# The last mixture of a two-block kernel: order of its eight jobs, place of its gather products, and cells of its weight ring

### What is the reference?

```python
def moe_swiglu(h, w_router, w_gate, w_up, w_down):
    logits = jnp.einsum('bsd,de->bse', h.astype(F32), w_router.astype(F32))
    top_val, top_idx = lax.top_k(logits, TOP_K_EXPERTS)
    top_w = jax.nn.softmax(top_val, axis=-1)
    combine = jnp.sum(jax.nn.one_hot(top_idx, N_EXPERTS, dtype=F32) * top_w[..., None], axis=-2)
    out = jnp.zeros_like(h)
    for e in range(N_EXPERTS):
        out = out + combine[..., e:e + 1].astype(h.dtype) * swiglu(h, w_gate[e], w_up[e], w_down[e])
    return out
...
        x = x + gt2 * f
    return rms_norm(x, g_final)
```

### What was edited?

The blocks of the eight jobs become 3, 2, 3, 3, 2, 3, 3, 2, and a table of constants maps ranks to jobs and gives the row offsets. The gather products of the next job, before all behind the sixth gate and up cell of a job's third step, stand in quarters behind the fourth to the seventh. In the last mixture the ring has three cells more: one in a new buffer whose first part is the tile `mlnw`, one in a part of the table of constants that earlier stages used, and one in `rowv` with the first half of the neighbouring tile `late`. They come fourth to sixth in the ring's order; the first of them to be filled waits for the last of the second layer's attention outputs. What lay in `rowv` and `late` for the last job moves to the arena. Cut to its core:

```diff
-FULL_JOBS = 5
-BLOCKS = [3 if j < FULL_JOBS else 2 for j in range(E2)]
-ROWS_AT = [min(j * SLOT_N, 64 * j + 32 * FULL_JOBS) for j in range(E2)]
+BLOCKS = [3, 2, 3, 3, 2, 3, 3, 2]
+RANK_OF_JOB = [sorted(range(E2), key=lambda i: (i > 0, -BLOCKS[i], i)).index(j) for j in range(E2)]
+ROWS_AT = [32 * sum(BLOCKS[:j]) for j in range(E2)]
+CELLS_2 = (3, 4, 5, 9, 10, 11, 6, 7, 8, 0, 1, 2)
...
-                    gu.append([narrow((first + at + k) % NCELL) for k in range(KD)])
+                    gu.append([narrow(CELLS_2[(first + at + k) % len(CELLS_2)]) for k in range(KD)])
...
-                    dn.append([narrow((first + at + k) % NCELL) for k in range(m)])
+                    dn.append([narrow(CELLS_2[(first + at + k) % len(CELLS_2)]) for k in range(m)])
...
+        added_cells = [spare_cell[:, 0:CELL], blob[:, CONST["cs"][0]:CONST["cs"][0] + CELL], row_tiles[:, 0:CELL]]
         cells = ring[:, :, :].rearrange("p s n -> p (s n)").rearrange("p (c n) -> p c n", c=NCELL)
+
+        def cell_at(c):
+            return cells[:, c, :] if c < NCELL else added_cells[c - NCELL]
...
                         for k in range(KD):
+                            if step == 0 and gu[0][k][0] == NCELL:
+                                sp.wait_ge(sem("o_in"), 2 * len(JOBS))
...
-                                if k == 5 and c == final and job + 1 < jobs:
-                                    if s:
+                                if 3 <= k < 7 and c == final and job + 1 < jobs:
+                                    if k == 3:
                                         pe.wait_ge(sem("moe2_actT"), BLOCKS_BEFORE[s])
-                                    gather(job + 1, x0)
-                                    gathered += 1
+                                    gather(job + 1, x0, range(2 * k - 6, 2 * k - 4))
+                                    gathered += k == 6
...
-                v.tensor_tensor(at_rank, bc(rank.unsqueeze(1), P, E2, E2), bc(iota[:, 0:E2].unsqueeze(2), P, E2, E2), ALU.is_equal)
+                v.tensor_tensor(at_rank, bc(rank.unsqueeze(1), P, E2, E2), bc(const("rank_of_job").unsqueeze(2), P, E2, E2), ALU.is_equal)
```

More of the change, by code:

```diff
@@ L49 @@
 for _n, _w in (("ident", P), ("ones", P), ("strips", 20), ("tneg", NT), ("cs", NT * P), ("ss", NT * P), ("ict", NT * P),
-               ("ist", NT * P), ("ccsc", 2 * P), ("cl", NT * P), ("sl", NT * P), ("causal", NT * T),
-               ("upto", NT * T), ("from", NT * T), ("negsel", 2 * NH), ("gsel", P), ("inv", 12), ("zero", 8), ("quarter", 4), ("eps", 1), ("order", 8)):
+               ("ist", NT * P), ("ccsc", 2 * P), ("cl", NT * P), ("sl", NT * P), ("from", NT * T), ("causal", NT * T),
+               ("upto", NT * T), ("negsel", 2 * NH), ("gsel", P), ("inv", 12), ("zero", 8), ("quarter", 4), ("eps", 1), ("order", 8), ("rank_of_job", 8), ("rows_at", 8)):
     CONST[_n] = (_at, _w)
@@ L189, in shape_constants @@
     put("order", np.tile(np.array([8192.0] + [-float(e) for e in range(1, E2)], np.float32), (P, 1)))
+    put("rank_of_job", np.tile(np.array(RANK_OF_JOB, np.float32), (P, 1)))
+    put("rows_at", np.tile(np.array(ROWS_AT, np.float32) - 1.0, (P, 1)))
     put("quarter", (np.arange(P)[:, None] // 32 == np.arange(4)).astype(np.float32))
@@ L281, in unit_plan @@
     n = len(RELEASES)
-    used = [max(at[4 * c:4 * c + 4]) for c in range(NCELL)]
+    used = [max(at[4 * c:4 * c + 4]) for c in range(NCELL)] + [0] * (len(CELLS_2) - NCELL)
+    cfull += [3 * loads for loads in quads[0:len(CELLS_2) - NCELL]]
     def narrow(cell):
@@ L300, in unit_plan @@
         if name == "moe2":
-            first, at, gu, dn = 3 * (wide % NS), 0, [], []
+            assert CELLS_2[0] == 3 * (wide % NS)
+            first, at, gu, dn = 0, 0, [], []
             for s in range(len(STEPS) + 1):
                 if s and (s - 1) % 3 == 0:
-                    first, at = (first + KD) % NCELL if s == 1 else first, 0
+                    first, at = KD if s == 1 else first, 0
                 if s < len(STEPS):
-                    gu.append([narrow((first + at + k) % NCELL) for k in range(KD)])
+                    gu.append([narrow(CELLS_2[(first + at + k) % len(CELLS_2)]) for k in range(KD)])
                     at += KD
@@ L413, in build @@
         hT = sb("hT", [P, KD, T])
-        late = sb("late", [P, 2 * D])
+        row_tiles = sb("row_tiles", [P, 2 * DBR + 2 * D])
+        rowv, late = row_tiles[:, 0:2 * DBR], row_tiles[:, 2 * DBR:2 * DBR + 2 * D]
+        spare_cell = sb("spare_cell", [P, CELL])
         grow = sb("grow", [P, 2, D])
         arena = sb("arena", [P, ARENA])
-        rowv = sb("rowv", [P, 2 * DBR])
-        mlnw = sb("mlnw", [P, DBR])
+        mlnw = spare_cell[:, 0:DBR]
         subln = sb("subln", [P, 2, HD])
@@ L498, in build @@
         quads = ring[:, :, :].rearrange("p s n -> p (s n)").rearrange("p (s n) -> p s n", s=4)
-        cell_full = [sem(f"cell{c}_full") for c in range(NCELL)]
+        cell_full = [sem(f"cell{c}_full") for c in range(NCELL)] + quad_full[0:len(CELLS_2) - NCELL]
+        added_cells = [spare_cell[:, 0:CELL], blob[:, CONST["cs"][0]:CONST["cs"][0] + CELL], row_tiles[:, 0:CELL]]
         cells = ring[:, :, :].rearrange("p s n -> p (s n)").rearrange("p (c n) -> p c n", c=NCELL)
+        def cell_at(c):
+            return cells[:, c, :] if c < NCELL else added_cells[c - NCELL]
         DMA1 = 16
@@ L529, in build @@
         last_sel = h_flat[:, 0:NT * last_n * P].rearrange("p (b n) -> p b n", b=NT)
-        last_selT = late[:, 0:last_n * T].rearrange("p (t n) -> p t n", t=last_n)
-        last_y, strip_gate = rowv[:, 0:last_n * 256].rearrange("p (t n) -> p t n", t=last_n), rowv[:, 768:1024]
+        last_selT = region(R_MG + 768, last_n, T)
+        last_y, strip_gate = region(R_MG + 768 + last_n * T, last_n, 256), region(R_MG + 768 + 2 * last_n * T, 256)
         def piece_bank(n):
@@ L605, in cell_in @@
                 sp.wait_ge(used, free)
-                sp.dma_start(cells[:, cell, 0:n], src).then_inc(cell_full[cell], 16)
+                sp.dma_start(cell_at(cell)[:, 0:n], src).then_inc(cell_full[cell], 16)
             def moe1_cells():
@@ L1447, in gate_up @@
                     pe.wait_ge(cell_full[cell], count)
-                    w = cells[:, cell, 0:8 * n].rearrange("p (b q c) -> p q b c", q=4, c=32)
+                    w = cell_at(cell)[:, 0:8 * n].rearrange("p (b q c) -> p q b c", q=4, c=32)
                     for t_ in range(blocks):
@@ L1463, in down @@
                                 last = mm(ps[32 * q:32 * q + 32, bank + t_ // 2, (t_ % 2) * 256:(t_ % 2 + 1) * 256],
-                                          rows[:, t_, o:o + 32], cells[:, cell, r * D + q * 256:r * D + (q + 1) * 256],
+                                          rows[:, t_, o:o + 32], cell_at(cell)[:, r * D + q * 256:r * D + (q + 1) * 256],
                                           start=opens and r == 0 and t_ % 2 == 0,
@@ L1467, in down, with gather @@
                     last.then_inc(used, 1)
-                def gather(j, x0):
+                def gather(j, x0, ks=range(KD)):
                     n = 32 * BLOCKS[j]
                     pe.wait_ge(sem("moe2_sel"), j + 1 if j + 1 < jobs else jobs + NT)
-                    for k in range(KD):
+                    for k in ks:
                         dst = ps[:, x0 + k // 4, (k % 4) * SLOT_N:(k % 4) * SLOT_N + n]
@@ L1476, in gather @@
                             last = mm_strips(dst, xn2[:, b, k * P:(k + 1) * P], sel[:, b, 0:n], start=b == 0, stop=b == NT - 1)
+                    if ks[-1] + 1 < KD:
+                        return
                     if j == jobs - 1:
@@ L1557, in large @@
                 def large():
-                    none = [0] * NCELL
+                    none = [0] * len(CELLS_2)
                     large_weights()
@@ L1562, in large @@
                     n = len(WIDTHS)
-                    per = [sum(e[0] == c for s in range(n) for e in gu[s + 1] + dn[s]) for c in range(NCELL)]
+                    per = [sum(e[0] == c for s in range(n) for e in gu[s + 1] + dn[s]) for c in range(len(CELLS_2))]
                     with pe.Fori(0, jobs - 1) as j:
@@ L2920, in order_experts @@
             def order_experts():
-                v.tensor_scalar(rank, rank, 1.0, None, ALU.add)
-                fence()
-                v.tensor_tensor(at_rank, bc(rank.unsqueeze(1), P, E2, E2), bc(iota[:, 0:E2].unsqueeze(2), P, E2, E2), ALU.is_equal)
+                v.tensor_tensor(at_rank, bc(rank.unsqueeze(1), P, E2, E2), bc(const("rank_of_job").unsqueeze(2), P, E2, E2), ALU.is_equal)
                 v.tensor_scalar(key, iota[:, 0:E2], -1.0, None, ALU.add)
@@ L3148, in index @@
                     hot = [hot2[:, 0], hot2[:, 1]]
[L3149 to L3155, removed]
+                    v.tensor_tensor(pos[:, :, 0:jobs], slots2, bc(const("rows_at").unsqueeze(1), P, NT, jobs), ALU.add)
                     fence()
```

### Where does the old version spend its time?

How to read it: one execution, slowest core, us unless ns; L and a number is a source line. 1 busy time by engine, 2 the same in 40 slices (tenths; PEclk the granted TensorE clock), 3 DMA queues, 4 the chain that set the end, 5 groups by cost and what they waited for, 6 DMA issues and landing times.

```text
span 1839.3 us, 34892 instructions
## 1 busy us (share of the span) xinstructions
PE 1734.9 (94%) x15210; PEld 1041.4 (57%) x15210; DVE 660.7 (36%) x1557; ACT 284.9 (15%) x662; POOL 13.5 (1%) x23
## 2 busy tenths in 40 slices
PE   7999999999999999999999999999999999977866
PEld 3655788885444555777765555344666666832322
DVE  5677677723333754422324734101111110111022
ACT  3212121012112342000002432000000010000001
POOL 0100000000000000000000000000000000000000
PEclk9999999999999999999999999999999999999999
DMA  9987761335995434677752414999999999999996
GB/s 360 361 300 275 276 250 69 141 112 209 380 420 202 166 110 144 227 253 263 254 208 97 149 71 171 365 403 395 393 391 409 396 397 403 420 419 421 419 421 282
DMA packets 153071, 524.29 MB, mean 285 GB/s; under 512 B 9632, under 2 KB 34560, under 8 KB 118800
## 3 DMA queue, kind: packets, MB, share of 16 engines
q1 hardware_dynamic: 149360, 509.15, 71.7%
q0 software_dynamic: 1696, 6.96, 1.1%
q10 hardware_dynamic: 1856, 5.86, 0.9%
HBM read 518.40 MB, written 3.54 MB: 284 GB/s over the span
## 4 chain that ended last, share of the span: by engine, by line
PE 78%; DMA 13%; DVE 5%; DVEq 1%; issue 1%; ACT 1%; SPq 0%; ACTq 0%
PE ps L1451 17%; PE ps L1237 8%; PE ps L1621 8%; PE ps L1463 8%; DMA ring<-in_down 5%; PE ps L1098 5%; PE ps L1219 4%; PE ps L1249 4%; DMA ring<-in_gate_up 4%; PE ps L877 4%; PE ps L1298 3%; DMA ring<-in_gate_up_last 3%; PE ps L1114 2%; PE ps L711 2%; PE ps L873 1%; PE ps L769 1%
## 5 line engine op out<-in xcount | busy, mean ns | idle before, releaser
L1451 PE MATMUL ps<-ring,arena 128*32 128x512 f32 (+1 forms) x4032 | 417.6, 558 | 30.9 <-DMA ring<-in_gate_up 22.3
L1451 PEld LDWEIGHTS ps<-ring,arena 128*32 128x32 f32 x4032 | 173.0, 110 | 258.0 <-issue 156.8
L1463 PE MATMUL ps<-ring,arena 128*32 128x256 f32 x3696 | 212.7, 380 | 22.8 <-DMA ring<-in_down 22.8
L1463 PEld LDWEIGHTS ps<-ring,arena 128*32 128x32 f32 x3696 | 148.9, 110 | 87.7 <-DMA ring<-in_down 26.3
L3185 DVE TENSOR_TENSOR arena<-arena,ps 128x256 f32<-128x256 f32 (+1 forms) x63 | 23.6, 375 | 381.5 <-ACT arena L2150 381.5
L1621 PE MATMUL ps<-ring,hT 128*128 128x512 f32 (+1 forms) x384 | 154.9, 554 | 1.5 <-DVE hT L2399 1.5
L1237 PE MATMUL ps<-hT,ring 128*128 128x256 f32 x704 | 153.8, 379 | 0.7 <-DVE hT L2399 0.7
L1237 PEld LDWEIGHTS ps<-hT,ring 128*128 128x128 f32 x704 | 133.6, 190 | 23.4 <-issue 5.5
L1621 PEld LDWEIGHTS ps<-ring,hT 128*128 128x128 f32 x384 | 69.1, 190 | 68.9 <-issue 67.0
L877 PE MATMUL ps<-hT,ring 128*128 128x256 f32 x384 | 88.2, 383 | 0.8 <-ACT hT L1881 0.8
L1098 PE MATMUL ps<-hT,ring 128*128 128x256 f32 x384 | 85.0, 379 | 0.0
(11 more groups left out here) (456 smaller groups left out, 1646.5 us busy)
## 6 DMA issues: line engine op xcount, KB each, us to landing
ring<-in_gate_up SPq DMA_DIRECT2D x160, 1024.0 KB, 8.9
ring<-in_down SPq DMA_DIRECT2D x104, 1024.0 KB, 10.6
ring<-in_gate_up_last SPq DMA_DIRECT2D x64, 768.0 KB, 9.0
ring<-in_w_ada SPq DMA_DIRECT2D x48, 768.0 KB, 6.1
ring<-in_w_in SPq DMA_DIRECT2D x36, 768.0 KB, 7.0
ring<-in_ada_w SPq DMA_DIRECT2D x24, 768.0 KB, 10.5
ring<-in_w_ada SPq DMA_DIRECT2D x24, 512.0 KB, 7.2
ring<-in_w_in SPq DMA_DIRECT2D x12, 1024.0 KB, 7.2
```

The costliest lines, as they stand in the source:

```text
L1451: last = mm(ps[32 * q:32 * q + 32, base + t_, 0:2 * n], src[:, k, 32 * t_:32 * t_ + 32], w[:, q], start=k == 0, stop=k == KD - 1)
L1463: last = mm(ps[32 * q:32 * q + 32, bank + t_ // 2, (t_ % 2) * 256:(t_ % 2 + 1) * 256], rows[:, t_, o:o + 32], cells[:, cell, r * D + q * 2 ...
```

### How long did it take before?

| | before |
|---|---|
| median of 3 runs | 1839.91 us (1839.3 to 1840.53) |
| profiled execution, its own time | 1841.21 us |
| its span | 1839.3 us |
| PE busy | 1734.9 us (94%) |
| DVE, ACT busy | 660.7 us (36%), 284.9 us (15%) |
| DMA, moved and mean rate | 524.29 MB, 285 GB/s |
| L1451 (gate and up products of the last mixture) | 417.6 us busy, 30.9 us idle before |
| L1463 (down products of the last mixture) | 212.7 us busy, 22.8 us idle before |
| cells of the last mixture, of one job | 16 of 1024 KB and 8 of 768 KB (gate and up), 11 of 1024 KB (down) |

### What happened to the run time?

The edit saved 0.98% of the run time.

The changed kernel takes 1822.32 us, median of 4 runs (1820.95 to 1822.89), against 1840.22 us before on the same chip (1839.3 to 1840.92): a ratio of 0.9902, 95% interval 0.9885 to 0.9919, or 17.9 us less. The profiled executions have spans of 1820.2 and 1839.3 us, 19.1 us apart; that of before, 1841.21 us by its own time, lies 1 us above its median.

What follows compares the result with a forecast made beforehand. The prediction took TensorE in long jobs and weight transfers in short ones to bound the last mixture by turns. It summed 1840 - 21 (order) - 7.5 (three cells) to about 1812 us, 8 times in 10 between 1804 and 1823 us.

Steps and rivals of the forecast that it cites:

- The four long jobs behind the first: Last mixture: each long job costs the weight stream 5.2 us, which alternating with short jobs gives back; 21 us in all.
- The three added cells: Ring of the last mixture: filled ahead of it while transfers nearly stand still, leaving 3.1 MB less behind; 7.5 us.
- A ring of nine cells and more: Last mixture: two long jobs fill the ring by some 10 us, four cells, which nine or twelve hold; no further stop.
- The end stays as it is: Kernel's end: last cell, last down products, spread, norm and store stay unchanged; nothing counted.
- The strongest way to the other side: Long jobs: busy TensorE itself slows the stream to 400 GB/s; with added waits, near 1848 us; slower by over 0.2%: 0.03.
- The spread gather products and the shorter ordering on VectorE: Last mixture: both lie off the path, since the transfers limit; nothing counted.

### Why the prediction came out as it did

The prediction was 1812 us, in a range of 1804 to 1823; the kernel took 1822.3 us, just inside it, in place of 1840.2. The direction and the main mechanism hold; the gain was 17.9 us where 28 were counted, and each term was too large or missing.

**Main cause of the gain: the order of the jobs.** TensorE needs 87.8 us for a long job, longer than the transfers of its weights; in the short jobs of the kernel before it was busy for 39 of 50 us. With the long jobs in a row the stream of weights is held by cells that aren't free; with a short one between, it no longer stops. The kernel before moved 399 GB/s between 1200 and 1575 us, the changed one 419. With the order alone undone the kernel took 1832.7 us in place of 1822.3, at 401 GB/s. With the ring of nine cells alone put back it took 1828.1 us, at 419 GB/s in that stretch.

**The four long jobs behind the first, counted at 4 x 5.2 = 21 us** (what each takes on TensorE beyond the transfer of its weights). They gave 17.9 us of transfer (20 GB/s over 375 us). The 5.2 us came from the weights' bytes alone. The same transfer engines also carry the jobs' rows and the instructions: in the kernel before 1.57 and 0.75 MB beside 165.5 MB between 1150 and 1575 us, 1.4%. A long job then moves, by estimate, 35.1 MB, 83.8 us at 419 GB/s, 4.0 us under TensorE's 87.8; over 375 us, 4.3 jobs, that is 17 us. In time the order gave less, 10.4 us by the run with it alone undone: part of what it wins is paid at the end, as told below.

**The three added cells, filled ahead of the mixture and counted at 7.5 us.** They gave 5.7 us by the bytes moved up to 1200 us, and 5.8 us by the run with nine cells. Right in kind, and a quarter less than counted. In the old order the cells and the spread gather products together gave 7.3 us (1840.0 to 1832.7).

**A ring of nine cells and more was to hold the lag of two long jobs.** With twelve cells it did (418 GB/s from 1680 to 1730 us, in long jobs). With nine it did up to 1575 us, but the rate fell to 399 to 413 GB/s in the last two long jobs.

**"The end stays as it is", counted at nothing.** This is the step that failed. The prediction took the mean rate of 16 engines, 419 GB/s, for the pace at which cells land. A cell is whole when the last of its 16 parts is there, so at the end the slowest engine counts. The Trainium skill, "DMA: Bandwidth & Descriptors", section "Why a DMA increments its semaphore by 16 and not by 1", says that a transfer runs on up to 16 engines that finish independently, each adding one to the count; the trace agrees, with 16 increments for a cell that lie 13.8 us apart at the end. About half of the engines fall behind the others as long as all have work. In the long jobs of the kernel before, engines ran out of work again and again (fewer than 16 packets under way in 11% of the time from 1200 to 1575 us, after the change in 0.1%) and stayed level (2 us apart up to 1600 us), so that only the short jobs' drift, 5.7 us, was paid for. The changed kernel doesn't pause, and pays for 13.8 us. Shared evenly over the engines that work would have ended 6.9 us sooner after, 2.8 us before: 4.1 us of the gain went there. With the rest: 17.9 + 5.7 - 4.1 = 19.5 us; the last down products start 19.2 us earlier in the profiled executions, and the medians lie 17.9 us apart.

**What makes half of the engines lag.** It follows the count of instructions, not TensorE's work. With some 40% of the last mixture's products, 30 packets of instructions (16 KB each) in place of 66 came in, and the landings lay 6.6 us apart in place of 13.8, though TensorE's steps took as long as before. With all products at a quarter of their columns, 65 packets came, and the landings lay 14.6 us apart, with TensorE idle for about half of the time. Summed over the 16 engines the lag is 110 us for 66 packets, 55 for 30 and 115 for 65: in each of the three runs 1.7 to 1.8 us for one packet. It grows in steps, one for a packet (35.3, 36.8, 38.4 us across two packets with fewer products), and stands between them. In the short jobs of the kernel before it grows alike, from 16.9 to 39.0 us over 13 packets between 1610 and 1760 us, 1.7 us for each. That the packets themselves hold up the engines that bring them is the reading that fits; the trace doesn't name the engine of a packet, and a packet's own record is only 1.07 us long, so the other 0.6 us stay open.

**The strongest way to the other side** (a busy TensorE slows the stream itself to 400 GB/s) falls: the stream moves 418 GB/s from 1680 to 1730 us with TensorE busy all of the time.

**The spread gather products and the shorter ordering on VectorE**, counted at nothing, weren't tried alone. The order undone alone costs 10.4 us and the three cells 5.8; the 1.7 us left of the 17.9 are within the scatter of the runs, and can as well be how order and cells act on each other. The mixture's products don't begin earlier: at 1142.4 us after, 1141.4 before.

### What carries over to other kernels?

Where jobs limited by an engine stand beside jobs limited by transfers, set them in turn, so that the surplus of one fills the lag of the other (10.4 us here); a ring that holds the lag of one group is then nearly enough, and further cells bring mainly what they can fetch ahead of time (5.8 us here). A stream that doesn't pause ends with its slowest transfer engine: look at the busy share in the last microseconds and at how far apart one transfer's increments lie, not at the mean rate. Instructions are transfers too: here the engines behind fell 1.7 to 1.8 us further back, added up, for each 16 KB of them, and it was paid for where the stream was the limit.

### What did the runs show that was not expected?

Half of the 16 transfer engines drifted up to 13.8 us behind the first over 600 us at a mean rate of 419 GB/s and a busy share of 1.01; neither number shows it.

Less than half of the products took the same time. Where of the four products of a block, one for each quarter of the columns, three were left out in six cells of eight, 167 recorded products took 40.85 us where 384 took 41.48. The four products of a block each write another 32 partitions, and these rows fit their running side by side: leaving three out makes nothing quicker. The Trainium skill, "TensorEngine Tiling (Array Packing)", section "Key Properties", says that different tiles of the array can load and multiply in parallel; these two rows agree.

TensorE holds up the first job by some 7 us: with every product of the mixture cut to a quarter of its columns, 418 and 419 GB/s moved between 1150 and 1200 us in place of 384 and 337, and the kernel took 1812.2 us in place of 1822.3.

With a quarter of the columns the granted clock was 0.50 (1.2 GHz) in most windows of 25 us of the mixture, with TensorE busy for 10 to 18 of 25 us; with some 40% of the products it stayed at 1.00 (2.4 GHz), with TensorE busy for 15 to 25 of 25 us. The time didn't suffer from the lower level, since the transfers set it.
